# Short-convolution pieces in a fixed pattern of four units, and weight scaling and token loads moved earlier

**Profile.** The page is one execution under the profiler, slowest core; times in us unless marked ns, Lnnn a source line. Parts: engine busy times, 40 slices in busy tenths (PEclk is TensorE's granted clock), DMA queues, the critical chain, the costliest instruction groups (busy, mean ns, idle before and its releaser), DMA issues.

```text
span 1948.7 us, 30063 instructions; the slowest of 8 cores (1937.8 to 1948.7 us)
## 1 busy us (share of the span) xinstructions
PE 1866.2 (96%) x11582; PEld 1131.9 (58%) x11582; DVE 1064.9 (55%) x1175; ACT 751.1 (39%) x822; POOL 109.1 (6%) x177
## 2 busy tenths in 40 slices
PE   0899899999999999999999999999999999999997
PEld 0555455555566666666666656556565565656565
DVE  4779698888761111113564454563636546354557
ACT  4659698778871011011224313222131221313244
POOL 0000000000000000000000000000000000000025
PEclk9899999999999999999999999999999999999999
DMA  9975755135454334446383434335344342544404
GB/s 265 260 226 122 152 141 119 31 66 95 79 94 109 65 68 90 82 72 115 97 145 66 87 66 87 67 64 89 71 81 85 65 87 47 106 69 84 69 20 173
DMA packets 40172, 193.62 MB, mean 99 GB/s; under 512 B 3936, under 2 KB 16480, under 8 KB 20832
## 3 DMA queue, kind: packets, MB, share of 16 engines
q0 software_dynamic: 18432, 132.65, 38.4%
q1 hardware_dynamic: 21600, 59.05, 9.3%
HBM read 315.94 MB, written 8.39 MB: 166 GB/s over the span
## 4 chain that ended last, share of the span: by engine, by line
PE 90%; DVE 3%; DMA 2%; ACT 2%; issue 2%; SPq 1%; POOL 0%; DVEq 0%; ACTq 0%; POOLq 0%
PE ps L664 31%; PE ps L419 16%; PE ps L684 13%; PE ps L500 10%; PE ps L454 8%; PE ps L620 6%; PE ps L716 2%; PE ps L520 1%; DMA xT<-xpT 1%; DMA xm<-xmT 1%; PE ps L538 1%; PE ps L634 1%; SPq L1472 1%; DVE sb_c L1049 0%; DVE xc L1114 0%
## 5 line engine op out<-in xcount | busy, mean ns | idle before, releaser
L664 PE MATMUL ps<-h2T,slab 128*128 128x342 bf16 x4128 | 600.6, 307 | 0.0
L664 PEld LDWEIGHTS ps<-h2T,slab 128*128 128x128 bf16 x4128 | 399.9, 97 | 200.5 <-issue 2.9
L684 PE MATMUL ps<-gated,slab 128*128 128x512 bf16 x1152 | 250.1, 379 | 0.0
L454 PE MATMUL ps<-hT,slab 128*128 128x342 bf16 (+1 forms) x1456 | 226.5, 310 | 7.2 <-DMA slab<-w_inp 2.1
L1373 DVE TENSOR_TENSOR xr<-ps,xr 128x1024 f32<-128x1024 f32 x144 | 172.2, 1220 | 98.2 <-PE ps L684 98.2
L419 PE MATMUL ps<-hT,slab 128*128 128x342 bf16 x1488 | 223.2, 308 | 0.0
L1341 DVE SCALAR_TENSOR_TENSOR acv<-upv,par_s,acv 128x1024 f32<-128x1024 f32 x88 | 112.8, 1281 | 194.4 <-ACT acv L992 194.3
L454 PEld LDWEIGHTS ps<-hT,slab 128*128 128x128 bf16 x1456 | 142.7, 98 | 89.5 <-issue 10.2
L684 PEld LDWEIGHTS ps<-gated,slab 128*128 128x128 bf16 x1152 | 112.8, 98 | 134.6
L419 PEld LDWEIGHTS ps<-hT,slab 128*128 128x128 bf16 x1488 | 144.8, 97 | 73.4
L1341 DVE SCALAR_TENSOR_TENSOR acg<-upg,par_s,acg 128x1024 f32<-128x1024 f32 x88 | 112.7, 1281 | 117.8 <-ACT acg L992 117.7
(11 more groups left out here) (142 smaller groups left out, 1823.8 us busy)
## 6 DMA issues: line engine op xcount, KB each, us to landing
slab<-w_up POOLq DMA_DIRECT2D x44, 1024.0 KB, 8.4
slab<-w_inp POOLq DMA_DIRECT2D x36, 1024.0 KB, 10.3
slab<-w_dn POOLq DMA_DIRECT2D x22, 1024.0 KB, 8.8
xt<-xw SPq DMA_DIRECT2D x16, 1024.0 KB, 11.1
xm<-xmT SPq DMA_DIRECT2D x16, 514.0 KB, 15.6
xs<-xmT SPq DMA_DIRECT2D x48, 171.0 KB, 6.0
xf<-xpT SPq DMA_DIRECT2D x16, 512.0 KB, 18.1
wst<-w_lx SPq DMA_DIRECT2D x8, 1024.0 KB, 13.0
```

The costliest lines, as they stand in the source:

```text
L454: last = pe.matmul(ps[:, bk, 0:c1 - c0], lhsT=wv[:, k, w0:w0 + 128], rhs=hT[:, k, c0:c1], start=(k == 0), stop=(k == KC - 1))
L664: last = pe.matmul(ps[:, 3 * wi + g, 0:GW], lhsT=wv[:, k, wi * 128:wi * 128 + 128], rhs=h2T[:, g, k, :], start=(k == 0), stop=(k == KC - 1))
L684: last = pe.matmul(ps[:, d0 + nb, :], lhsT=wd[cl // 2][:, cl % 2, m * 128:(m + 1) * 128], rhs=gated[H % 2][:, cl, nb * 512:(nb + 1) * 512] ...
```

**Starting point.**

| | before |
|---|---|
| median of the runs | 1949.26 us |
| profiled execution | 1950.47 us |
| span of the slowest core (2) | 1948.7 us |
| spans of all cores | 1937.8 to 1948.7 us |
| TensorE busy | 1866.2 us (96%) |
| VectorE busy | 1064.9 us (55%) |
| ScalarE busy | 751.1 us (39%) |
| chain that ended last | PE 90%, DVE 3%, DMA 2%, ACT 2% |

**Reference program.**

```python
h = rmsnorm(x, g_mix)
p = h @ w_in                       # lru_x, lru_gate, sc_b, sc_c, sc_v, gate_lru, gate_sc
xc = causal_dwconv(lru_x, lru_conv_w) + lru_conv_b            # 4 taps
y_lru = rg_lru(xc, lru_wa, lru_ba, lru_wx, lru_bx, lru_lambda)  # gates, then a scan in time
y_lru = (gelu(lru_gate) * y_lru) @ lru_w_out
y_sc = (sc_b * causal_dwconv(sc_c * sc_v, sc_conv_w)) @ sc_w_out  # 3 taps
merged = sigmoid(gate_lru) * y_lru + sigmoid(gate_sc) * y_sc
x = x + merged @ w_o
h = rmsnorm(x, g_ffn)
u = causal_dwconv(h @ ffn_w_up, ffn_conv_w)
ff_gate, ff_val = u[..., :D_FF], u[..., D_FF:]
x = x + (silu(ff_gate) * ff_val) @ ffn_w_down
return rmsnorm(x, g_final)
```

**Patch.** The pieces of chunks 2 to 7 get a fixed order: chunk c takes units 4(c-2) to 4(c-2)+3, with one piece after `ga` in each and one, in the fourth unit two, after `gx`. So c and v fill the first three units, and all three b pieces and the taps stand in the fourth. Before, unit 0 had four pieces, units 22 and 23 one each, and the others two or three. ScalarE's `sc_acc` now follows the read of the third v piece. Unit 0 projects only `lx` 2, unit 1 `lx` 3 and 4. VectorE scales the last half of the weights in unit 1, and not in unit 2; `lx_scale(3)` moves to the end of its unit 1. GpSimd holds slab ("in", 14) back until token group 7 is in.

```diff
-    for i in range(24):
-        for _ in range(2 if i in (6, 14) else 1):
-            plan[i][0].append(rest.pop(0))
-        if i < 22:
-            plan[i][1].append(rest.pop(0))
-        if i in (0, 5, 9, 13, 18):
-            plan[i][1].append(rest.pop(0))
-        if i == 0:
-            plan[i][2].append(rest.pop(0))
+    for c in range(2, 8):
+        for u in range(4):
+            plan[4 * (c - 2) + u][0].append(rest.pop(0))
+            plan[4 * (c - 2) + u][1] += [rest.pop(0) for _ in range(2 if u == 3 else 1)]
...
+def acc_unit(i):
+
+    for p in PLAN[i][1]:
+        if p[0] == "sc" and p[2:] == ("v", 2):
+            return p[1]
     return None
...
-    return [2, 3] if i == 0 else [i + 3] if i + 3 < NU else []
+    return [2] if i == 0 else [3, 4] if i == 1 else [i + 3] if i + 3 < NU else []
...
                 for p in PLAN[i][1]:
                     read_piece(p)
+                if acc_unit(i) is not None:
+                    sc_acc(acc_unit(i))
...
-                if 1 <= i < NU - 2:
+                if i == 1:
+                    scale_weights(7)
+                elif 1 < i < NU - 2:
                     lx_scale(i + 2)
...
-                    if i == 2:
-                        scale_weights(7)
-                    late = len(PLAN[i][1]) if acc_place(i, 2) is None else PLAN[i][1].index(("sc", acc_place(i, 2), "b", 0))
-                    for p in PLAN[i][1][:late]:
+                    for p in PLAN[i][1]:
                         read_piece(p)
                     conv_tap(i + 1, 2)
-                    for p in PLAN[i][1][late:]:
-                        read_piece(p)
                     narrow(i + 1)
+                    if i == 1:
+                        lx_scale(3)
...
+                if SLABS[j] == ("in", 14):
+
+                    pool.wait_ge(xT_in[7 % 6], 16)
```

More of the change, by code:

```diff
@@ L83 @@
 PIECE_NO = {p: n for n, p in enumerate(PIECES)}
[L86 to L92, removed]
+THREE = PIECE_NO[("lg", 6, 1)]
+def acc_unit(i):
+    for p in PLAN[i][1]:
+        if p[0] == "sc" and p[2:] == ("v", 2):
+            return p[1]
     return None
-THREE = PIECE_NO[("lg", 6, 1)]
 def piece_bank(p):
@@ L904, in scalar_program @@
                         read_piece(p)
-                if acc_place(i, 0) is not None:
-                    sc_acc(acc_place(i, 0))
                 if i < NPRE:
@@ L915, in scalar_program @@
                 gate_tanh(i, 1)
-                if acc_place(i, 1) is not None:
-                    sc_acc(acc_place(i, 1))
                 if i >= NPRE:
@@ L922, in scalar_program @@
                                bias=1.0).then_inc(root_done, 1)
-                if acc_place(i, 2) is not None:
-                    sc_acc(acc_place(i, 2))
                 if 1 <= i < NU - 2:
```

**After the run.** The kernel now needs 0.79% more time.

The changed kernel takes 1962.24 us (median of 5 runs) against 1948.09 us for the kernel before in the same runs. The ratio is 1.0079, 95% interval 1.0065 to 1.0092: about 14 us slower. The forecast was 1941 us, so the time lies outside the range and on the other side. Some executions of every kernel are disturbed and take longer; ratios leave these out (but count two executions of the kernel before at about 1973 us, which lowers the ratios of the experiments a little), medians do not, and without all of them the medians are 1948.0 us for the kernel before, 1962.1 for the changed one and, for the four kernels of the experiments, in their order, 1952.4, 1941.8, 1960.8 and 1962.7.

A forecast was written before the change was run, and what follows sets the result against it. TensorE was taken to bound the units. 10.5 us of waits, 2 of later waits and 2 of clock, less 5 for b pieces, gave about 9.5 us; 8 for the slowest core made 1941 us, range 1932 to 1950.

The forecast's parts named there:

- TensorE bounds the stretch, so only its idle time and clock can change: Stretch of the units: TensorE is busy for all but a few microseconds and the number of matmuls stays the same.
- the old waits: Four TensorE waits between about 168 and 227 us, 10.5 us together, to go; three later narrowed-input waits to give 2 us.
- A wait of 5 us for the b pieces, in every fourth unit: First b piece read only after the taps, so the third waits about 1 us for its bank, in six units.
- The 5.2 us for the token groups of unit 8 were to go: Wait between about 168 and 227 us: to vanish as groups 4 and 5 leave about 25 us sooner.
- The clock of 0.93 around 200 us was to come back to 1, worth 2 us: Clock between about 168 and 227 us follows idle time; up to 3.5 us possible, 2 taken.
- The narrowed input and the slab behind the token groups: Waits to go: 2.2 us in the unit scaling the last weights, 2.1 us for the slab; 2 of 2.6 us later.
- The pattern was to take 2 of the 2.6 us: Three late narrowed-input waits, 2.6 us together, in units short of pieces: the even pattern should take 2 us.
- the 1.0 us ahead of the row sums: TensorE's wait for the read-out ahead of the window's row sums, between about 168 and 227 us: 1.0 us to go.
- The held slab no longer shares bandwidth with group 7: Loads for unit 8: named beside the earlier groups as a reason for the 10.5 us of waits to go; no own size.
- The way to a slower kernel that the forecast named: Taps late by 2 to 3 us in each of six units, dragging the scan chain: 15 us or more, about 1953 us.

The follow-up runs named there:

- the four kernels of the experiments: Changed kernel with, in order: slab ("in", 0) in its own place, 1953.59 us; old piece order, 1941.83; old projections and scaling of units 0 to 2, 1961.14; no hold, 1963.05.

**Why the prediction was wrong.**

The forecast was 1941 us and 8 us of gain; the kernel takes 1962.24 us, 14 us more than before. The main cause is one slab load that the new piece order makes late. The third c piece of chunk 7, the last reader of the slab in its slot, moved from unit 19 to unit 21. The slab behind it in that slot feeds the projection for unit 24, which also stands in unit 21, one gate pair and one piece later. TensorE waits 6.1 to 8.4 us for it, on every core (mean 7.1), and starts the projection at a granted clock of 0.50, so that it takes 8.6 to 9.6 us where 7.1 is normal, about 9 us in all. With that slab alone loaded into a free place of its own the kernel took 1953.59 us, ratio to the kernel before 0.9993 (0.9931 to 1.0055), and the mean core was through with the units 11.2 us sooner. Without outliers the median was 1952.4 us, against 1962.1 for the changed kernel and 1948.0 for the kernel before: 9.6 us came back, about 4 us of the loss stay.

Point by point:

- **"TensorE bounds the stretch, so only its idle time and clock can change"** held. The mean core ends the units 13.1 us later, of which 10.8 us are longer waits (24.0 for 13.2) and about 2.3 us are matmuls that took longer than they do elsewhere in the same trace.
- **The step that failed most: only loads that had waited before were looked at.** The sum had the old waits and the new one of the b pieces. It did not ask of each slab when the new order frees its slot and when it is needed. From the plan: last reader in unit 21, need in unit 21, about 2 us apart, and the same slab, alone in the queue, took 8.0 us to land in the kernel before. That was readable without a run of the change. This absent term is about 9 of the 21 us between forecast and measurement; the points on the token groups, ScalarE and the clock hold most of the others.
- **A wait of 5 us for the b pieces, in every fourth unit**, was right in mechanism and size: six waits, 5.3 us. In the first of these units VectorE's taps run from 167.84 to about 170.5 us, the first read-out ends at 171.2, and the third b piece starts at 171.46 after 1.26 us of idling:

```profile
167.71 2.48 PE L447 MATMUL ps<-hT,slab 128*128 128x342 bf16 x16
167.84 2.67 DVE L1038 SCALAR_TENSOR_TENSOR sb_c<-sb_cv,par_s,sb_c 128x1026 f32<-128x1026 f32 x2
170.69 0.51 DVE L1059 TENSOR_TENSOR zT<-ps,sb_c 128x342 bf16<-128x342 f32 x1 [0.17 <-DVE sb_c L1038]
171.46 2.48 PE L447 MATMUL ps<-hT,slab 128*128 128x342 bf16 x16 [1.26 <-DVE zT L1059]
```

- **The 5.2 us for the token groups of unit 8 were to go**, because groups 4 and 5 would leave about 25 us sooner. They did leave sooner (136.33 us instead of 168.52), but the last quarter of the projection waits for the last group. Its wait shrank only from 5.2 to 4.3 us on the slowest core, and the mean of all waits for groups did not fall: 3.7 us before, 3.8 to 5.4 with the new piece order and the earlier loads, by execution. The last group did land sooner, 17.9 us after its issue (190.38 to 208.32) where it had been 23.4 (192.83 to 216.27). But it is also needed sooner: the last quarter of unit 8's projection could start 13.6 us after that issue (at 203.99) and not 18.2 (at 211.05). The difference is unit 5's third piece, 2.3 us of cover that the pattern moved to unit 7, and the 2.1 us slab wait that went away. With the old piece order and the rest of the change the group waits were 1.9 us on average. The same step, a piece fewer in unit 13, gave a second wait of 0.3 to 2.6 us on six of the eight cores for the groups of unit 16.
- **The clock of 0.93 around 200 us was to come back to 1, worth 2 us.** The wait for the token groups stayed there, and so did the 0.93; the slab's wait added a second 0.93 between 400 and 450 us. The granted clock was 1.00 from 396 to 424 us, 0.50 (the lower of the two levels) from 435 to 437 us, right behind the wait of 8.4 us, and 1.00 again from 439 us. The Trainium skill, in "TensorE: Matmul & The Clock Gate", section "What's actually happening", has the engine fall to 1.2 GHz once it has been idle and return to 2.4 GHz under sustained work. The trace agrees: 0.50 was granted behind the 8.4 us wait, where 32 matmuls took 8.87 us, and 7.08 us where nothing had waited. Shorter waits need not cost this: behind 1.26 us of idling the 16 matmuls of a b piece took 2.48 us, as they do without a wait.
- **The narrowed input and the slab behind the token groups** (2.2, 2.6 and 2.1 us) went, as forecast: neither is left in the list of waits. The pattern was to take 2 of the 2.6 us and took all, though one of these three waits, 1.06 us at 385.40 us, stands ahead of unit 18 and not in a unit short of pieces. Of the 1.0 us ahead of the row sums 0.6 stayed.
- **Not seen, a term put at nothing: a wait for ScalarE in unit 1**, 3.3 us on all cores. Unit 0 has two pieces and one projection fewer, so `ga` of unit 1 starts 12.5 us after that of unit 0, and not 24.3. ScalarE, in its own order, must first do `xc_start(2)`, which needs `lx_scale(2)` on VectorE, and that stands behind a scan. Timeline of the changed kernel, core 0:

```profile
126.56 0.59 PE L513 MATMUL ps<-xcb,gwa_s 128*128 128x512 bf16 x2
126.74 2.35 DVE L1137 TENSOR_TENSOR_SCAN ii<-ab,small,ii 128x1024 f32<-128x1024 f32 x1 [0.17 <-DVE ii L1266]
129.00 1.20 DVE L1076 TENSOR_TENSOR ab<-ps,RS 128x1024 f32<-128x1024 f32 x1
130.41 1.24 ACT L817 ACTIVATE xc<-ab,par_s 128x1024 f32<-128x1024 f32 x1 [3.64 <-DVE ab L1076]
131.56 1.09 ACT L834 ACTIVATE rr<-ps,small 128x1024 f32<-128x1024 f32 x1
132.80 1.01 PE L513 MATMUL ps<-xcb,gwx_s 128*128 128x512 bf16 x2 [3.32 <-ACT rr L834]
```

- With the projections and scaling of the first units put back, the 3.3 us were gone, and the kernel took 1961.14 us, ratio 1.0057 (1.0014 to 1.0100): a small part, and not the cause.
- **"The held slab no longer shares bandwidth with group 7"** counted for nothing here: without the hold the kernel took 1963.05 us and the groups landed as fast, because the pattern itself frees that slab's slot later.
- **The way to a slower kernel that the forecast named**, late taps that drag the scan along for 15 us or more (1953 us), is not what happened: the b pieces cost their 5.3 us and the narrowed input, which would show a late scan chain, has no wait at all.

A gain of the forecast's size did exist, and the pattern lost it. With the old piece order, and scaling, projections and hold as changed, the kernel took 1941.83 us, ratio 0.9953 (0.9909 to 0.9996). That this is the forecast figure is in part chance, as the forecast had the pattern in it, with 2 us gained and 5 lost. The fixed pattern then costs 21.3 us at the end of the units. By mean waits, with the old order and with the pattern, that is 7.1 us for the slab, 3.9 for the b pieces (1.4 to 5.3), 3.5 for token groups (1.9 to 5.4, though 3.8 in another execution with the same first units) and 3.3 for ScalarE (1.1 to 4.4), less 2.6 for the narrowed input that the pattern does remove. These and small ones make the difference of all waits, 16.1 us (24.0 - 7.9). Of the other 5 us the slow projection is 1.9. By the timelines about 1.3 us more are matmuls that took longer behind ScalarE's wait (16 of them took 3.4 to 4.8 us on six of the eight cores, where 2.5 is normal), and about 1.3 us are matmuls behind the waits for token groups. No run split these off.

**What to carry to other kernels.**

When work is reordered under a fixed ring of buffers, list for each buffer its last reader and the first need of what is loaded next into it, old order against new. A piece of 2.3 us that moves two units can turn 24 us of lead (406.5 to 430.6) into 2. "Irregular" places of filler work are worth a look before they are made regular: here a third piece in units 5 and 13 covered a 1 MB load, and early pieces gave the slab its lead. Where a change bundles a reordering with earlier loads, time the two apart: one was worth 8 us at the end of the units, the other cost 21.

**What the hardware showed that was not expected.**

The two token groups issued around 190 us land at two speeds, in pairs of neighbouring cores. With the slab in its own place one core of each pair, 1, 2, 5 and 6, had them after 11.1 to 11.7 us, and its neighbour, 0, 3, 4 and 7, after 13.7 to 14.5; the cores with fast groups waited 1.3 to 2.3 us for token groups, the others 4.5 to 6.9. In the changed kernel the split is weaker (13.3 and 13.8 us in the first pair, 1.6 to 3.1 us apart in the others), and without the hold it is the even cores that are fast (11.1 to 12.5 us against 14.1 to 14.8), so it is not fixed to a core. Lines of the answer on DMA of cores 4 and 5 of the kernel with the slab in its own place, 186 to 206 us:

```profile
xT<-xpT POOLq DMA_DIRECT2D x2, 1024.0 KB, 14.5
...
xT<-xpT POOLq DMA_DIRECT2D x2, 1024.0 KB, 11.7
```

The Trainium skill, in "HBM Reference", section "Specifications (TRN2)", says that the two cores of a pair share the bandwidth of one memory stack. The pairing of the landing times fits that, but no run here had one core of a pair idle, so it is not shown.
